# A seventh place in a weight ring, paid for with GpSimd's DMA scratch

## The chip, the cores and the metric

The kernel runs on 1 core of one Trainium2 chip, in one launch. The metric is the device time of that launch in microseconds, the median of the runs. Before the change three runs gave 1022.01 us (1019.27 to 1023.16).

## What is computed

One inference step of a small hybrid diffusion backbone in float32: two streams (a context of 128 tokens, a latent grid of 128 tokens), width 1024, two layers. Layer 0 mixes tokens with HGRN2 beside grouped-query attention ("even"), layer 1 with multi-scale retention ("odd"). Each layer ends with a hierarchical mixture of experts: a group is chosen, then two of its eight experts, 32 experts in all.

```python
def hier_moe(h, w_group, b_group, w_expert, b_expert, w_gate, w_up, w_down):
    ...
    g_prob = jax.nn.softmax(xf @ w_group.astype(F32) + b_group.astype(F32), axis=-1)
    p_grp, g_idx = lax.top_k(g_prob, 1)
    ...
    act = jax.nn.silu(jnp.einsum('td,edf->tef', x, w_gate)) * jnp.einsum('td,edf->tef', x, w_up)
    act = act * combine[..., None].astype(act.dtype)
    y = jnp.einsum('tef,efd->td', act, w_down)
...
    for l in range(DEPTH):
        mc = ada_mod(c_ctx[None], mod_w[l], mod_b[l])
        ms = ada_mod(c, mod_w[l], mod_b[l])
        hc = modulate(rms_norm(xc, norm1_g[l]), mc[0], mc[1])
        ...
        xc = xc + (mc[2] * oc.astype(F32)).astype(xc.dtype)
        ...
        hc = modulate(rms_norm(xc, norm2_g[l]), mc[3], mc[4])
        ...
        xc = xc + (mc[5] * hier_moe(hc, *moe_args).astype(F32)).astype(xc.dtype)
```

Every weight of all 32 experts of both layers is read once, together with the modulation, projection and mixer weights.

## The kernel before

All large weights go through one stream, `STREAM`, of 147 loads of 2 MB each (16 KB in each of 128 partitions). The order is written out in `weight_stream`: four modulation blocks, the even projections with more modulation blocks between them, two loads of `even_out`, 48 MoE loads of layer 0, twelve `odd_in`, two states, four `odd_out`, and 48 MoE loads of layer 1. SyncE issues them in that order, from lines 578 (all but the experts) and 658 (experts, in two pieces of 1 MB), 645 for the last experts' down weights in four pieces.

The loads land in a ring of `RING` = 6 places of 16 KB per partition. The loop from line 149 deals them to places in turn; for each load it notes its place (`SLOT_OF`) and which earlier load last had that place (`BEFORE`). SyncE waits before an issue until TensorE has used that earlier load (`used`, a semaphore that TensorE raises once per load, in stream order):

```python
if BEFORE[n] is not None:
    sp.wait_ge(used, BEFORE[n] + 1)
sp.dma_start(dst, src).then_inc(landed[SLOT_OF[n]], 16)
```

TensorE waits for `landed` of the place before it multiplies (`arrived`). SyncE works through its list in order, so everything behind a wait waits too.

The MoE part of a layer is eight laps (`LAPS`) of six loads: gate, up and down weights of four experts. Laps 0 and 5 are done as two wide steps, in which two experts at a time take 64 columns of tokens each; the six others as one step with four experts of 32 columns each. Lap 0 has fixed experts and can be loaded ahead of the routing; from lap 1 on the experts come in an order by load that VectorE computes, and SyncE waits for it once per layer (`order_ready`, line 652). Two spare places in scratch memory (`SPARE`, with `HT` and `E` for the second) take the first two loads of lap 1.

In the odd mixer, three pairs of `odd_in` loads are multiplied by a seven-product scheme, for which VectorE adds blocks of weights; `SUMS` are two ring places that hold such sums for a while, and the other loads there go round the four left.

GpSimd has a DMA queue of its own. At the start it issues the router weights of layer 0 (`router_weights`, lines 678 and 680), small parameters, the HGRN norm and the states (lines 713 and 716). Then it stores modulation rows to a table in memory (`store_rows`, line 701) and, when all are stored and the mixer is done, reads six of them back, each broadcast over 128 partitions (`spread`, line 707): the gates, gains and shifts of both streams, 512 KB each. The shifts go to `E`. VectorE needs gains and shifts for the normalized input of the experts (`scale_h`, line 1841, in `mixer_end`). After the six come the router weights of layer 1 and two last gates (line 710). VectorE multiplies the router weights `RW` into `RWG` (lines 1790 and 1801).

The DMA scratch of GpSimd's queue is not named before: the build reserves 16 KB of each partition.

Of the kernel before, what the change touches and what calls it, by code (L numbers as in the profile page):

```python
# [16 lines left out]
KT = D // P  # L17
# [9 lines left out]
NG, EG = 4, 8  # L27
NE = NG * EG
# [3 lines left out]
NFIXED, NWIDE = 4, 4  # L32
NSORT = NE - NFIXED
REST_ROUNDS = -(-(S * P - NARROW) // WIDE)
RING = 6
SLOT = 4096
MB = 6
BIG = 1.0e30
# [35 lines left out]
LAPS = laps()  # L74
# [23 lines left out]
def weight_stream():  # L98

    items = [("mod", 0, b, q) for b in (1, 0) for q in (0, 1)]  # L100
    late = list(MOD_LATE)
    for i, c in enumerate(EVEN_ORDER):
        items.append(("even_in", c))
        if i:
            l, b = late.pop(0)
            items += [("mod", l, b, 0), ("mod", l, b, 1)]
    items += [("mod", l, b, q) for l, b in late for q in (0, 1)]
    items += [("even_out", q) for q in range(2)]
    items += [("moe", 0, lap, j) for lap in range(len(LAPS)) for j in range(RING)]
    items += [("odd_in", c) for c in ODD_ORDER]  # L110
    items += [("state", d) for d in range(2)]
    items += [("odd_out", q) for q in range(4)]
    items += [("moe", 1, lap, j) for lap in range(len(LAPS)) for j in range(RING)]
    return items


# [16 lines left out]
AT = {item: n for n, item in enumerate(STREAM)}  # L133
# [11 lines left out]
_ring, _last, _level = 0, {}, {}  # L145
# [2 lines left out]
_turn = list(range(RING))  # L148
for _n, _item in enumerate(STREAM):
    if _item == ("odd_in", ODD_FIRST):  # L150
        _a = [SLOT_OF[AT[("moe", 0, len(LAPS) - 1, _j)]] for _j in range(RING)]
        SUMS = _a[4:]
        _turn, _ring = _a[:4], 0
    elif _item == ("odd_in", 7):
        _turn, _ring = [_a[3], _a[0], _a[4], _a[5], _a[1], _a[2]], 0
        for _x in SUMS:
            _last[_x] = AT[("odd_in", ODD_PAIRS[-1][1])]
    if _item[0] == "moe" and _item[2] == 1 and _item[3] < SPARE:
        _slot = RING + _item[3]
    else:  # L160
        _slot = _turn[_ring % len(_turn)]
        _ring += 1
    SLOT_OF.append(_slot)
    BEFORE.append(_last.get(_slot))
    _last[_slot] = _n
    _level[_slot] = _level.get(_slot, 0) + 16 * PARTS[_n]
    LEVEL.append(_level[_slot])


def backbone(nc, A, O, MROW):  # L170
    ctx = ExitStack()
    with ctx:
# [382 lines left out]
        def _(sp):  # L555
# [58 lines left out]
            while n < len(STREAM):  # L614
                if STREAM[n][0] != "moe":
                    load(n)
                    n += 1
                    continue
                l = STREAM[n][1]
                for lap, (kind, who) in enumerate(LAPS):  # L620
                    if lap == 1:
                        sp.wait_ge(order_ready, 2 * l + 1)
                    if lap == len(LAPS) - 1:
                        sp.wait_ge(count_ready, l + 1)
                        most = sp.value_load(CNT[0:1, 0:1], min_val=0, max_val=S * P)
                        with sp.If(most > 0):
                            ov = OV[l]
                            sp.wait_ge(used, AT[("moe", l, lap, 0)])
                            with sp.Fori(0, REST_ROUNDS) as r:
                                with sp.Fori(0, NPAIR) as p:  # L630
                                    for m in range(3):
                                        sp.wait_ge(ov["used"], (r * NPAIR + p) * 3 + 1)
                                        src = expert_source(l, m, p)
                                        dst = ring[:, m, :].rearrange("p (a b) -> p a b", b=src.shape[2])
                                        sp.dma_start(dst, src).then_inc(ov[f"in{m}"], 16)
                            sp.wait_ge(ov["used"], REST_ROUNDS * NPAIR * 3 + 1)
                    ids = {}
                    for j in range(RING):
                        m, first = (j // 2, 2 * (j % 2)) if kind == "quad" else (j % 3, 2 * (j // 3))
                        if BEFORE[n] is not None:  # L640
                            sp.wait_ge(used, BEFORE[n] + 1)
                        if split_down(STREAM[n]):
                            for u in range(4):
                                at = SLOT // 4 * u
                                sp.dma_start(ring[:, SLOT_OF[n], at:at + SLOT // 4].rearrange("p (a b) -> p a b", a=1),  # L645
                                             down_rows(l, ids[u], j - 4)).then_inc(landed[SLOT_OF[n]], 16)
                            n += 1
                            continue
                        for u in range(2):
                            how, v = who[first + u]  # L650
                            if first + u not in ids:
                                ids[first + u] = v if how == "expert" else sp.value_load(  # L652
                                    ORDER[0:1, v:v + 1], min_val=NFIXED, max_val=NE - 1)
                            if u and SLOT_OF[n] == RING + 1:
                                sp.wait_ge(h_ready, 2 * l + 2)
                            src = one_expert(l, m, ids[first + u])
                            dst = piece(SLOT_OF[n], u)
                            sp.dma_start(dst.rearrange("p (a b) -> p a b", b=src.shape[2]), src)\  # L658
                                .then_inc(landed[SLOT_OF[n]], 16)
                        n += 1  # L660
# [14 lines left out]
        @block.gpsimd  # L675
        def _(pool):
            def router_weights(l):
                pool.dma_start(RW[:, :, NE:], A["moe_w_group"][l].rearrange("(k p) g -> p k g", k=KT))\
                    .then_inc(router_in, 16)
                pool.dma_start(RW[:, :, 0:NE], A["moe_w_expert"][l].rearrange("(k p) g -> p k g", k=KT))\  # L680
                    .then_inc(router_in, 16)

            router_weights(0)
            pool.dma_start(QNG[:, 0, :], A["attn_qn_g"][0].partition_broadcast(P)).then_inc(late_params_in, 16)
# [1066 lines left out]
        def _(dve):  # L1751
# [32 lines left out]

            def router_weights(l):

                dve.wait_ge(router_in, 32 * (l + 1))
                dve.wait_ge(cols_ready, 4 * l + 4)
                for s in range(S):
                    ins = V.tensor_tensor(RWG[:, s, :, :], RW[:, :, :],  # L1790
                                          bcast(COLS[:, l, COL_OF[4], s, :].unsqueeze(2), [P, KT, NG + NE]), ALU.mult)
                    if s == 0:
                        st.mark(ins)
                ins.then_inc(router_ready, 1)

            def router_shift(l):

                dve.wait_ge(router_in, 32 * (l + 1))
                dve.wait_ge(cols_ready, 4 * l + 4)
                for s in range(S):  # L1800
                    st.mark(V.tensor_tensor(RWG[:, s, :, :], RW[:, :, :],
# [695 lines left out]
            dve.wait_ge(ht_ready_a, 16)  # L2497
            dve.wait_ge(ht_ready_v, 16)
            token_sums()
            dve.wait_ge(used, AT[("moe", 0, len(LAPS) - 1, RING - 1)] + 1)  # L2500
            sums_b1(0)
            sums_diagonal(0)
            sums_b2(0)
# [168 lines left out]
```

## Time and profile before

| | |
|---|---|
| median of the runs | 1022.01 us (3 runs, 1019.27 to 1023.16) |
| profiled execution: span, first to last instruction | 1019.6 us |
| profiled execution: its own time | not listed apart; the span lies inside the runs' range |
| TensorE (PE) matmul busy | 898.4 us, 88% |
| VectorE (DVE), ScalarE (ACT) busy | 327.0 us, 193.8 us |
| bytes moved by DMA | 329.19 MB, mean 323 GB/s |
| of them SyncE's queue (q1) and GpSimd's (q0) | 313.44 MB and 13.35 MB |

The profile cuts the span into 40 slices of 25.5 us and prints for each the GB/s that DMA moved. The even mixer lies at 43 to 276 us, the MoE of layer 0 at 276 to 500, the odd mixer with its projection at 508 to 785, the MoE of layer 1 at 785 to 1010. "Busy" of PE includes time in which the matmuls run at the lower of the clock's two levels; PEclk is the granted share. A wait is put down to what ended it last.

### The profile page before, as it was taken

The numbers are of one execution on the slowest core, as the hardware profiler recorded it, in microseconds if no ns is written. First come the engines' busy times: TensorE is split into PE (matmuls) and PEld (weight loads), VectorE is DVE, ScalarE is ACT, GpSimd is POOL, SyncE is SP. The second block draws the span as 40 slices with busy tenths as digits, with TensorE's granted clock in tenths as the row PEclk, the third lists the DMA queues.
The fourth block names the chain that finished last, engine by engine and source line by source line (L and its number), as shares of the span: only waits on it lengthen the run. The fifth ranks groups of instructions, "written<-read, shape, count | busy, mean of one in ns | idle before, by whom it ended". The sixth has DMA issues, their size and how long they took to land.

```text
span 1019.6 us, 14120 instructions
## 1 busy us (share of the span) xinstructions
PE 898.4 (88%) x5911; PEld 516.0 (51%) x5911; DVE 327.0 (32%) x798; ACT 193.8 (19%) x367; POOL 34.3 (3%) x62
## 2 busy tenths in 40 slices
PE   1899999989699778997799999999996997799975
PEld 0686455654665444554444444444446654445542
DVE  2113246733722111120386814331028121111203
ACT  2122113331111000100340013543002111111102
POOL 3000000121000000000000000001000000000000
PEclk9799999999699998997999999999997998989989
DMA  9999978999497999999954455146835979999997
GB/s 309 402 355 375 355 263 308 399 416 381 184 365 293 422 421 421 419 420 418 393 190 164 166 210 202 41 166 247 347 134 231 373 292 422 420 421 420 421 418 310
DMA packets 74088, 329.19 MB, mean 323 GB/s; under 512 B 5772, under 2 KB 6148, under 8 KB 50212
## 3 DMA queue, kind: packets, MB, share of 16 engines
q1 hardware_dynamic: 69012, 313.44, 77.7%
q0 software_dynamic: 4400, 13.35, 3.6%
q10 hardware_dynamic: 608, 1.44, 0.4%
q8 instruction: 49, 0.80, 0.3%
q14 instruction: 19, 0.16, 0.0%
HBM read 322.11 MB, written 6.09 MB: 322 GB/s over the span
## 4 chain that ended last, share of the span: by engine, by line
PE 68%; DMA 22%; DVE 4%; SPq 3%; ACT 2%; issue 1%; POOL 0%; DVEq 0%; POOLq 0%; ACTq 0%
PE PS L773 66%; DMA ring<-in_moe_w_down 12%; DMA ring<-in_moe_w_gate 5%; DMA E<-mod_rows 2%; DMA ring<-in_mod_w 2%; SPq L645 1%; SPq L658 1%; ACT HT L1436 0%; SPq L652 0%; DVE H L1862 0%; PE PS L1352 0%; PE PS L1076 0%; DVE modrows L1892 0%; PE PS L1081 0%; ACT scratch L1408 0%
## 5 line engine op out<-in xcount | busy, mean ns | idle before, releaser
L773 PE MATMUL PS<-ring,scratch 128*32 128x256 f32 (+3 forms) x2592 | 298.7, 469 | 52.2 <-DMA ring<-in_moe_w_gate 36.6
L773 PEld LDWEIGHTS PS<-ring,scratch 128*32 128x32 f32 (+2 forms) x2592 | 145.5, 129 | 198.9 <-issue 155.2
L773 PE MATMUL PS<-ring,HT 128*128 128x512 f32 x432 | 190.5, 594 | 3.2 <-ACT HT L1436 1.7
L773 PEld LDWEIGHTS PS<-ring,HT 128*128 128x128 f32 x432 | 80.6, 190 | 99.4 <-issue 95.9
L773 PE MATMUL PS<-scratch 128*128 128x512 f32 (+3 forms) x480 | 115.1, 431 | 3.1 <-DVE scratch L2560 2.9
L773 PE MATMUL PS<-scratch,H 128*128 128x128 f32 x640 | 84.0, 288 | 3.3 <-DVE scratch L2263 3.3
L773 PEld LDWEIGHTS PS<-scratch,H 128*128 128x128 f32 x640 | 78.9, 201 | 10.7 <-issue 10.7
L773 PEld LDWEIGHTS PS<-scratch 128*128 128x128 f32 (+2 forms) x480 | 55.4, 187 | 56.1 <-issue 46.3
L2377 DVE TENSOR_TENSOR scratch<-PS,scratch 128x256 f32<-128x256 f32 x20 | 8.5, 425 | 193.6 <-ACT scratch L1616 193.6
L773 PE MATMUL PS<-ring,cpad 128*32 128x256 f32 x768 | 48.3, 407 | 15.2 <-DMA ring<-in_mod_w 15.2
L773 PE MATMUL PS<-ring,modrows 128*128 128x512 f32 x120 | 52.5, 592 | 0.0
L773 PE MATMUL PS<-HT,ring 128*128 128x256 f32 x192 | 45.0, 399 | 3.2 <-ACT HT L1436 3.2
L1616 ACT ACTIVATE scratch<-PS 128x256 f32<-128x256 f32 x20 | 7.7, 384 | 187.9 <-PE PS L773 187.9
L773 PEld LDWEIGHTS PS<-HT,ring 128*128 128x128 f32 x192 | 38.4, 201 | 9.5 <-ACT HT L1436 3.3
L773 PEld LDWEIGHTS PS<-ring,cpad 128*32 128x32 f32 x768 | 24.9, 116 | 33.7 <-issue 15.8
L773 PEld LDWEIGHTS PS<-ring,modrows 128*128 128x128 f32 x120 | 22.8, 190 | 28.7 <-issue 28.5
L2308 DVE COPY scratch<-PS 128x512 f32<-128x512 f32 x20 | 13.8, 691 | 67.7 <-PE PS L773 67.7
L1625 ACT ACTIVATE scratch<-PS 128x512 f32<-128x512 f32 x20 | 11.9, 597 | 110.3 <-PE PS L773 110.3
L1408 ACT ACTIVATE scratch<-X 128x1024 f32<-128x1024 f32 (+1 forms) x12 | 10.9, 909 | 77.6 <-DVE X L1836 72.3
L1603 ACT ACTIVATE scratch<-PS 128x512 f32<-128x512 f32 x20 | 11.9, 598 | 51.8 <-PE PS L773 51.8
L1835 DVE TENSOR_TENSOR scratch<-PS,scratch 128x1024 f32<-128x1024 f32 x2 | 2.4, 1224 | 59.8 <-PE PS L773 59.8
L2386 DVE COPY scratch<-PS 128x512 f32<-128x512 f32 x20 | 13.7, 686 | 24.2 <-PE PS L773 24.0
(312 smaller groups left out, 698.5 us busy)
## 6 DMA issues: line engine op xcount, KB each, us to landing
ring<-in_moe_w_up SPq DMA_DIRECT2D x64, 1024.0 KB, 18.6
ring<-in_moe_w_gate SPq DMA_DIRECT2D x56, 1024.0 KB, 16.9
ring<-in_moe_w_down SPq DMA_DIRECT2D x56, 1024.0 KB, 17.5
ring<-in_mod_w SPq DMA_DIRECT2D x24, 2048.0 KB, 15.6
ring<-in_odd_w_in SPq DMA_DIRECT2D x12, 2048.0 KB, 13.2
ring<-in_even_w_in SPq DMA_DIRECT2D x7, 2048.0 KB, 9.2
ring<-in_moe_w_down SPq DMA_DIRECT2D x16, 512.0 KB, 17.5
ring<-in_odd_w_out SPq DMA_DIRECT2D x4, 2048.0 KB, 7.7
```

The lines of the kernel that those rows point to most:

```text
L645: sp.dma_start(ring[:, SLOT_OF[n], at:at + SLOT // 4].rearrange("p (a b) -> p a b", a=1), down_rows(l, ids[u], j - 4)).then_inc(landed[SLO ...
L658: sp.dma_start(dst.rearrange("p (a b) -> p a b", b=src.shape[2]), src)\
L773: return nc.tensor.matmul(out, lhsT, rhs, start=start, stop=stop, skip_group_check=True, **kw)
L1408: A_(junk, x, SQUARE, accum_out=total).then_inc(sq_ready, 1)
L1603: return A_(XG[:, par, 4 * half:4 * half + 4, :].rearrange("p k t -> p (k t)"), PS[:, 4 + half, :], COPY)
L1616: A_(SILB, PS[:, 6, 0:FE], SILU).then_inc(silu_ready, 1)
L1625: A_(YG[:, 1, :], PS[:, 5, :], COPY).then_inc(yg1_ready, 1)
L1835: st.link(V.tensor_tensor(g, PS[:, 2 * s:2 * s + 2, :].rearrange("p b n -> p (b n)"), g, ALU.mult))
L2308: return V.tensor_copy(XG[:, par, 4 * half:4 * half + 4, :].rearrange("p k t -> p (k t)"), PS[:, 4 + half, :])
L2377: V.tensor_tensor(ACTB, PS[:, 6, FE:2 * FE], SILB, ALU.mult).then_inc(act_ready, 1)
L2386: V.tensor_copy(YG[:, 0, :], PS[:, 4, :]).then_inc(yg0_ready, 1)
```

## The change

The ring gets a seventh place. It takes the room that GpSimd's DMA scratch had: that is set to 1 KB (`POOL_RING`), 15 KB less per partition. A lap keeps six loads (`EACH`). The router weights, whose rows are short, are loaded by GpSimd in two halves of the contraction each, so VectorE waits for 64 instead of 32 on `router_in`. The loads are dealt to seven places in turn; at the odd mixer the turn is made of the place that the last lap did not use and the first four that it did, then of all seven.

```diff
-RING = 6
+RING = 7
+EACH = 6
+POOL_RING = 1024
...
-    items += [("moe", 0, lap, j) for lap in range(len(LAPS)) for j in range(RING)]
+    items += [("moe", 0, lap, j) for lap in range(len(LAPS)) for j in range(EACH)]
...
     if _item == ("odd_in", ODD_FIRST):
-        _a = [SLOT_OF[AT[("moe", 0, len(LAPS) - 1, _j)]] for _j in range(RING)]
+        _a = [SLOT_OF[AT[("moe", 0, len(LAPS) - 1, _j)]] for _j in range(EACH)]
         SUMS = _a[4:]
-        _turn, _ring = _a[:4], 0
+        _turn, _ring = [_x for _x in range(RING) if _x not in _a] + _a[:4], 0
     elif _item == ("odd_in", 7):
-        _turn, _ring = [_a[3], _a[0], _a[4], _a[5], _a[1], _a[2]], 0
+        _turn, _ring = _turn[2:] + _a[4:] + _turn[:2], 0
...
-                    for j in range(RING):
+                    for j in range(EACH):
...
             def router_weights(l):
-                pool.dma_start(RW[:, :, NE:], A["moe_w_group"][l].rearrange("(k p) g -> p k g", k=KT))\
-                    .then_inc(router_in, 16)
-                pool.dma_start(RW[:, :, 0:NE], A["moe_w_expert"][l].rearrange("(k p) g -> p k g", k=KT))\
-                    .then_inc(router_in, 16)
+                for cols, name in ((slice(NE, NE + NG), "moe_w_group"), (slice(0, NE), "moe_w_expert")):
+                    w = A[name][l].rearrange("(k p) g -> p k g", k=KT)
+                    for ks in (slice(0, KT // 2), slice(KT // 2, KT)):
+                        pool.dma_start(RW[:, ks, cols], w[:, ks, :]).then_inc(router_in, 16)
...
-                dve.wait_ge(router_in, 32 * (l + 1))
+                dve.wait_ge(router_in, 64 * (l + 1))
...
-    nc = bacc.Bacc("TRN2", target_bir_lowering=False, num_devices=1)
+    nc = bacc.Bacc("TRN2", target_bir_lowering=False, num_devices=1, dynamic_dma_scratch_size=POOL_RING)
```

The stream keeps its order. What moves is which earlier use releases a load. Run by hand, the dealing loop gives (a lap's loads numbered 0 to 5):

| load | place, and the load whose use it waits for, before | with the change |
|---|---|---|
| layer 0, lap 1, load 2 | 3, lap 0 load 0 | 4, second `even_out` |
| layer 0, lap 1, load 5 | 0, lap 0 load 3 | 0, lap 0 load 2 |
| layer 0, lap 2, load 3 | 4, lap 1 load 3 | 4, lap 1 load 2 |
| layer 0, lap 7, load 5 | 0, lap 6 load 5 | 1, lap 6 load 4 |
| layer 1, lap 1, load 2 | 3, lap 0 load 0 | 0, fourth `odd_out` |
| layer 1, lap 7, load 5 | 5, lap 6 load 5 | 4, lap 6 load 4 |

On SyncE the first load that waits for a place is the second modulation block behind the even projections instead of the first; from there on its rows read alike, with waits for other numbers. Before, at the start of the stream:

```order
L578 DMA ring<-in_mod_w 128x4x1024 x4
L578 DMA ring<-in_even_w_in 128x8x512
L612 DMA const<-in_consts 128x2182 [waits params_in]
L578 DMA ring<-in_even_w_in 128x8x512
L578 DMA ring<-in_mod_w 128x4x1024 [waits used] x2
L578 DMA ring<-in_even_w_in 128x8x512 [waits used]
```

And with the change:

```order
L580 DMA ring<-in_mod_w 128x4x1024 x4
L580 DMA ring<-in_even_w_in 128x8x512
L614 DMA const<-in_consts 128x2182 [waits params_in]
L580 DMA ring<-in_even_w_in 128x8x512
L580 DMA ring<-in_mod_w 128x4x1024
L580 DMA ring<-in_mod_w 128x4x1024 [waits used]
L580 DMA ring<-in_even_w_in 128x8x512 [waits used]
```

One load more goes out before the first wait for a use.

On GpSimd the rows around the six broadcasts of layer 0 (`scratch` and `E` from `mod_rows`) and the router weights of layer 1 behind them, with the change:

```order
L709 DMA scratch<-mod_rows 128x1024 [waits rows_out,mix_ready,state_out,out_sem]
L709 DMA scratch<-mod_rows 128x1024 x3
L709 DMA E<-mod_rows 128x1024 x2
L683 DMA RW<-in_moe_w_group 128x4x4 [waits router_ready]
L683 DMA RW<-in_moe_w_group 128x4x4
L683 DMA RW<-in_moe_w_expert 128x4x32 x2
L712 DMA modrows<-mod_rows 128x1024 [waits gate_in]
L712 DMA modrows<-mod_rows 128x1024
```

Before there was one row for each of the two router weights, with eight slices of the contraction in place of four; the same holds at the head of the queue, where the router weights of layer 0 stand in front of all else.

## Rows read from the trace of the kernel before

**Rows 1.** The page: span, GB/s in 40 slices, SyncE's weight queue.

```profile
span 1019.6 us, 14120 instructions
...
GB/s 309 402 355 375 355 263 308 399 416 381 184 365 293 422 421 421 419 420 418 393 190 164 166 210 202 41 166 247 347 134 231 373 292 422 420 421 420 421 418 310
...
q1 hardware_dynamic: 69012, 313.44, 77.7%
```

**Rows 2.** The page: the chain that ended last, its shares by line.

```profile
PE PS L773 66%; DMA ring<-in_moe_w_down 12%; DMA ring<-in_moe_w_gate 5%; DMA E<-mod_rows 2%; DMA ring<-in_mod_w 2%; SPq L645 1%; SPq L658 1%; ACT HT L1436 0%; SPq L652 0%; DVE H L1862 0%; PE PS L1352 0%; PE PS L1076 0%; DVE modrows L1892 0%; PE PS L1081 0%; ACT scratch L1408 0%
```

**Rows 3.** Windows: length, busy us of PE, PEld, DVE, ACT, POOL, clock, DMA share, GB/s.

```profile
282.00:330.00 48.00, 48.00 (x432) 28.75 (x432) 11.27 (x33) 6.39 (x15) 0.00 (x0) 1.00 0.84 328
340.00:480.00 140.00, 113.70 (x984) 69.23 (x986) 23.51 (x64) 12.39 (x29) 0.00 (x0) 0.90 1.01 420
500.00:700.00 200.00, 192.76 (x511) 90.69 (x510) 101.30 (x159) 62.71 (x104) 2.72 (x5) 0.99 0.48 175
780.00:834.00 54.00, 53.39 (x445) 35.93 (x445) 15.21 (x60) 8.06 (x17) 0.00 (x0) 0.97 0.84 328
850.00:980.00 130.00, 115.00 (x952) 65.65 (x948) 25.36 (x68) 15.77 (x35) 0.53 (x1) 0.95 1.01 421
```

**Rows 4.** Waits of SyncE's queue: total us, times, longest us.

```profile
SPq L578 <- PE PS L773: 330.8, 37, 52.0
SPq L658 <- PE PS L773: 282.2, 43, 22.5
...
SPq L652 <- DVE ORDER L2282: 31.6, 2, 17.3
```

**Rows 5.** Timeline of SyncE, 268 to 330 us: start, us, what it issues.

```profile
268.72 1.46 SPq L658 DMA_DIRECT2D scratch<-in_moe_w_gate  x2
...
279.83 4.27 SPq L658 DMA_DIRECT2D ring<-in_moe_w_up  x4
...
302.52 9.70 SPq L658 DMA_DIRECT2D ring<-in_moe_w_gate  x4
320.43 1.99 SPq L658 DMA_DIRECT2D ring<-in_moe_w_up  x4
328.22 1.77 SPq L658 DMA_DIRECT2D ring<-in_moe_w_down  x4
```

**Rows 6.** Timeline of TensorE: start, us, what; idle before it and who ended it.

```profile
353.92 6.54 PE L773 MATMUL PS<-ring,scratch 128*32 128x256 f32 x64 [6.30 <-DMA ring<-in_moe_w_gate]
...
707.63 55.20 PE L773 MATMUL PS<-ring,scratch 128*128 128x512 f32 x128 [0.69 <-ACT scratch L1739]
...
1005.42 1.92 PE L773 MATMUL PS<-ring,scratch 128*32 128x512 f32 x16 [0.93 <-DMA ring<-in_moe_w_down]
```

**Rows 7.** The chain in order of time, around 224 us: start, us, what.

```profile
224.30 24.47 DMA E<-mod_rows
248.79 2.00 DVE H L1841
```

**Rows 8.** Timeline of GpSimd's queue: issues, and the idle time before them.

```profile
8.48 1.52 POOL L716 DMA_DIRECT2D scratch<-in_state_hgrn  x2
78.25 1.20 POOL L701 DMA_DIRECT2D mod_rows<-modrows  x2 [68.25 <-DVE modrows L1767]
...
221.65 2.14 POOL L707 DMA_DIRECT2D scratch<-mod_rows  x4 [9.23 <-ACT HT L1592]
...
514.05 0.53 POOL L753 DMA_DIRECT2D H<-in_ret_gn_g  x1 [274.90 <-ACT HT L1436]
```

**Rows 9.** The router weights' tile, whole run: readers, and issue to landing.

```profile
L1801 DVE TENSOR_TENSOR RWG<-RW,COLS x4: 451/452/454, 214.9 to 445.9; 128x288 f32<-128x288 f32 x4
...
DMA to landing us min/median/max: 5.5/8.8/13.4
```

**Rows 10.** Scratch tile, 221 to 223 us: the four first broadcasts, layer 0.

```profile
DMA to landing us min/median/max: 8.1/11.4/14.6
```

**Rows 11.** E tile, 707 to 713 us: the two last broadcasts, layer 1.

```profile
DMA to landing us min/median/max: 18.8/20.8/22.7
```

More of the change, by code:

```diff
@@ L112, in weight_stream @@
     items += [("odd_out", q) for q in range(4)]
-    items += [("moe", 1, lap, j) for lap in range(len(LAPS)) for j in range(RING)]
+    items += [("moe", 1, lap, j) for lap in range(len(LAPS)) for j in range(EACH)]
     return items
@@ L1796, in router_shift @@
             def router_shift(l):
-                dve.wait_ge(router_in, 32 * (l + 1))
+                dve.wait_ge(router_in, 64 * (l + 1))
                 dve.wait_ge(cols_ready, 4 * l + 4)
@@ L2499, in _ @@
             token_sums()
-            dve.wait_ge(used, AT[("moe", 0, len(LAPS) - 1, RING - 1)] + 1)
+            dve.wait_ge(used, AT[("moe", 0, len(LAPS) - 1, EACH - 1)] + 1)
             sums_b1(0)
```

## The prediction

> **What bounds the kernel now.** I read the page's slices and queues first, then the chain of waits, then a table of windows by stage, and last SyncE's own waits and issues in order of time.
>
> The slices show a DMA share that is not high throughout: at 420 GB/s in two long stretches, 160 to 250 GB/s and less in between [rows 1]. The chain puts two thirds on TensorE's matmuls, and of the rest nearly all on transfers of MoE weights into the ring [rows 2]. The windows say which stage is limited by what [rows 3]. From 340 to 480 us and from 850 to 980 us, late in the two MoE layers, DMA runs at a share of 1.01 and 420 to 421 GB/s without a pause, while TensorE is busy 113.70 of 140 us and 115.00 of 130 us: these stretches end when the last weight has arrived. From 500 to 700 us, in the odd mixer, TensorE is busy 192.76 of 200 us and DMA runs at 175 GB/s: more prefetch can buy nothing there by itself. In between lie the openings of the two MoE layers, 282 to 330 and 780 to 834 us: TensorE is full, 48.00 of 48 and 53.39 of 54 us, and DMA moves 328 GB/s, though everything that it leaves undone there is waited for later.
>
> Why does DMA pause in an opening? SyncE's queue waits for TensorE, to get a place back (330.8 us in 37 waits at the line of the other loads, 282.2 us in 43 at that of the MoE loads), and twice, 31.6 us in all, for the expert order [rows 4]. The issues in order of time show it [rows 5]: after the order wait two spare-place loads go out at 268.72 us and later, the next load only at 279.83, when TensorE has used the first item of lap 0; then 302.52, 320.43, 328.22. The result is seen at TensorE [rows 6]: it waits 6.30 us for a gate load at 353.92, and in both layers the last expert's down weights come last (1005.42 us in layer 1, after a wait of 0.93 us).
>
> **Part 1: the seventh place.** A load of the ring waits for the use of the item seven loads back where it was six (the table of the change). Every item is 2 x 1024 KB, 2.097 MB. Where DMA never pauses, at 420 GB/s, that is 2.097 / 0.420 = 4.99 us.
>
> In the opening of layer 0, DMA leaves 48 x (1 - 328/420) = 10.5 us unused, in layer 1 54 x (1 - 328/420) = 11.8 us [rows 3]. The third load of lap 1 no longer waits for TensorE's first step but finds a place that even_out left, so it follows the spare loads without a pause; from there on every load is released by a use one item earlier. At the last pause, before the issue at 328.22 us, DMA is then one item further, and no more than one, since the place holds one. From there DMA does not pause until the layer ends, so its last item lands one item's time earlier: -4.99 us. TensorE does not become the bound instead: it sits idle for 26.3 of the 140 us after 340, and needs 5.0 of them. In layer 1 the same: -4.99 us, TensorE idle for 15.0 of 130 us. The ends for each term: nothing at all (if the pauses merely move) and 10.5 or 11.8 us (if every pause went). I take one item, since the rule of release gives it and the row of the steady stretch prices it. The two add up: what layer 0 saves only shifts the odd mixer, which TensorE sets, to an earlier start and DMA, at 175 GB/s there, has time to fill the ring again before layer 1 opens.
>
> The Trainium skill, page "DMA: Bandwidth & Descriptors", section "Where 436 GB/s comes from", says that loads from HBM are held at about 358 GB/s per core. By that an item would take an estimated 5.86 us, and the two gains together 11.7 us. The rows of 130 and 140 us at 420 GB/s disagree, and the measurement decides.
>
> What is late next: the same stream. TensorE still waits in laps 2 to 7, only 5 us less.
>
> **Part 2: GpSimd's small DMA scratch.** It can only make GpSimd's transfers wait for one another. Where does that reach the chain? At one place: the six broadcasts of 512 KB (gate, gain, shift) issued from 221.65 us [rows 8]. The chain waits for the last from 224.30 for 24.47 us, to 248.77, and VectorE starts on it at 248.79 [rows 7]. So each us by which the last of the six lands later is a us on the end, and an earlier landing could give back at most about the 2.00 us of that instruction. In layer 1 the last two land 18.8 and 22.7 us after their issue, which lies before 713 us [rows 11], under output-projection matmuls that run from 707.63 for 55.20 us [rows 6]: at least 27 us of cover. I take 0 for layer 0: the six are already in flight together, and the load stream beside them is the same, since both its issues and its progress are one item ahead. Bounds from the nearest rows: in layer 1 the last lands 22.7 us after issue where it is 24.5 here, so -1.8 us; the other end is one transfer at a time, below.
>
> The Trainium skill, page "DMA: Bandwidth & Descriptors", sections "Terms" and "The descriptor swizzle", gives a descriptor as 16 bytes and a 1 MiB transfer to 128 partitions as 9 of them per engine and direction; by that 1 KB holds an estimated 64, and the six, if cut likewise, need 54. No run here shows it yet.
>
> **Part 3: router weights in two pieces each.** Two more transfers per layer on GpSimd's queue, and possibly one after another. Layer 0: queued behind them are nine small parameter loads, hgrn_norm and the two state loads; before, these two were issued from 8.48 us on, and then the queue idles 68.25 us, until its first store at 78.25 [rows 8]. A router load takes 5.5 to 13.4 us to land, median 8.8 [rows 9]. Four in turn are 22 to 54 us, and two state loads behind them as much as two more, so the queue is free between 33 and 80 us, by the median at 53: before 78.25, but for the worst end, which costs 2 us. VectorE first reads the router weights at 214.9 us, long after. Layer 1: issued behind the six broadcasts, read last at 445.9 us [rows 9], and behind them only the two last-gate loads, after which the queue idles 274.90 us to 514.05 [rows 8]: four times 13.4 us is covered. Cost 0. The start could even gain a little, as GpSimd's transfers, spread over more time, take less from the first weights (the first slice moves 309 GB/s, the second 402 [rows 1]): two state loads of 256 KB put off are 0.52 MB, at 402 GB/s 1.3 us. I take 0, since what is put off is carried before the next weights are due, and keep 1.3 us as the end.
>
> The new places of the odd loads change which sums share a place; TensorE's stretch there stands as it is: 0. VectorE's higher thresholds for the router semaphore cost nothing.
>
> **Sum.** -4.99 - 4.99 + 0 + 0 = -10.0 us. The profiled execution has a span of 1019.6 us; the median of the runs is 1022.0, so 2.4 us lie around the span or between executions. Span 1009.6, time 1012.0 us.
>
> **Rivals.**
> 1. *One of the two gains is lost*, because the six broadcasts of layer 0 land about 5 us later in a denser stream, or the pause in one opening only moves. For it: the landing is on the chain without slack. Against: SyncE's backlog is the same, one item on. 1022.0 - 5.0 = 1017.0 us.
> 2. *No gain*: the place is there, but DMA pauses for the expert order, 31.6 us in all, and not for places. For it: the longest pause of each layer is that one. Against: the four issues behind it. 1022.0 us.
> 3. *Slower: GpSimd's scratch holds one transfer at a time.* The first of the four scratch broadcasts needs 8.1 us to land even when it leads [rows 10]; six in turn are 48.6 us, from 221.65 to 270.3 instead of 248.8: +21.5, in layer 1 48.6 us, still under the 55.20 us of matmuls. Net +11.5: 1033.5 us. It decides from the point where the sixth lands after 248.8 + 10 = 258.8 us. Against: the change splits only the router loads, whose pieces are many small runs, and leaves the broadcasts whole.
> 4. *More per place*: were the late stretches slower, a place would be worth more: at the 328 GB/s of the openings [rows 3] 6.39 us each, so 1022.0 - 12.8 = 1009.2 us. The rows at 420 speak against it. By the Trainium skill's 358 GB/s (the page and section named in part 1) an estimate is 1010.3 us.
>
> **How the numbers follow.** About 0.5%, 5.1 us, is what a measurement of this kernel can tell from no change. Forecast 0.79, rival 1 0.08, rival 2 0.06, rival 3 0.05, rival 4 0.02. The forecast's own range is 1012.0 with 1.8 us for the broadcasts, 1.3 us at the start and the 1.2 to 2.7 us by which the runs shown lie around their median (1019.27 to 1023.16), which do not all fall together: about 1008.5 to 1015.5. It reaches to rival 1 at 1017.0; with rival 4 inside, 0.89 is held. Faster by over 0.5% (below 1016.9): forecast, rival 4 and half of rival 1, 0.85; within 0.5%: the other half and rival 2, 0.10; slower: 0.05.
>
> **What would show each step.** Right: SyncE issues the third load of lap 1 straight after the spare loads, at 271 to 274 us and not at 280; the opening windows of both layers move one item more, about 328 + 2097/48 = 372 GB/s; the 6.30 us wait of rows 6 shrinks by most of 5 us; the last matmuls that wait for down weights come 5 us earlier in layer 0 and 10 us earlier in layer 1 (about 995.4); the sixth broadcast lands within 2 us of 24.47. Wrong: pauses of the same length in the openings (rival 2), or a chain that waits for the broadcast past 251 us (rivals 1, 3). Wrong in part 3: a first store of GpSimd later than 78.25 us.

## The result, and the profile after

Median 1003.89 us (4 runs, 1001.79 to 1007.43) against 1021.55 us for the kernel before on the same chip (4 runs, 1019.27 to 1023.16): a ratio of 0.9839, 95% interval 0.9816 to 0.9861. The kernel is faster, by 17.7 us where 10.0 were predicted, and the time lies below the range. The profiled execution has a span of 1001.6 us and a time of 1003.46 us.

The page of the changed kernel, the lines that answer to [rows 1, 2]:

```profile
span 1001.6 us, 14124 instructions
...
GB/s 343 387 401 403 385 299 312 398 419 262 257 422 325 421 420 421 421 419 416 389 208 168 168 255 164 42 168 265 341 128 144 422 324 423 419 420 421 421 418 307
...
q1 hardware_dynamic: 69012, 313.44, 78.5%
...
PE PS L775 66%; DMA ring<-in_moe_w_down 13%; DMA ring<-in_mod_w 3%; DMA ring<-in_moe_w_gate 3%; DMA E<-mod_rows 2%; SPq L647 2%; SPq L660 0%; ACT HT L1438 0%; DVE H L1856 0%; DVE H L1864 0%; PE PS L1354 0%; PE PS L1078 0%; DVE X L1879 0%; DVE modrows L1894 0%; PE PS L1083 0%
```

The same bytes, the same bounds on the chain. Two things differ: the first slice moves 343 GB/s where it moved 309, and the slices of the MoE openings are fuller.

Windows of the changed kernel, the five stages of [rows 3] moved to where they now lie (length, busy us of PE, PEld, DVE, ACT, POOL, clock, DMA share, GB/s):

```profile
274.00:322.00 48.00, 48.00 (x436) 28.60 (x436) 11.27 (x33) 6.39 (x15) 0.00 (x0) 1.00 0.91 371
330.00:470.00 140.00, 117.88 (x1009) 69.25 (x1002) 23.84 (x65) 12.77 (x30) 0.00 (x0) 0.90 1.01 420
488.00:688.00 200.00, 193.22 (x512) 90.91 (x513) 100.43 (x158) 62.54 (x104) 2.71 (x5) 0.99 0.50 182
768.00:822.00 54.00, 53.39 (x451) 35.31 (x453) 14.95 (x59) 8.05 (x17) 0.00 (x0) 0.98 0.91 371
834.00:964.00 130.00, 116.27 (x1008) 67.41 (x996) 25.73 (x69) 15.85 (x36) 0.54 (x1) 0.97 1.01 420
```

Both openings move 371 GB/s instead of 328. The prediction had 372: one item more in 48 us. The late stretches stay at 420, a pause nowhere, and TensorE is a few us busier in them.

SyncE's issues, which answer to [rows 5] (start, us, what):

```profile
260.86 1.46 SPq L660 DMA_DIRECT2D scratch<-in_moe_w_gate  x2
263.08 0.33 SPq L660 DMA_DIRECT2D HT<-in_moe_w_gate  x1
264.18 0.34 SPq L660 DMA_DIRECT2D E<-in_moe_w_gate  x1
265.01 7.49 SPq L660 DMA_DIRECT2D ring<-in_moe_w_up  x4
274.75 8.62 SPq L660 DMA_DIRECT2D ring<-in_moe_w_down  x4
```

The third load of lap 1 goes out at 265.01 us, straight behind the two spare loads, while the first expert matmul comes only at 267.59. Before, it stood until 279.83, after TensorE's first use. That is the step on which part 1 rested. (The 271 to 274 us that were said for it counted from the stretch's old place in the span; it now begins 7.9 us earlier, at 260.86 for 268.72.)

TensorE, the row that answers to the 353.92 of [rows 6], and the last down weights:

```profile
341.21 6.47 PE L775 MATMUL PS<-ring,scratch 128*32 128x256 f32 x64 [3.12 <-DMA ring<-in_moe_w_gate]
...
987.45 1.92 PE L775 MATMUL PS<-ring,scratch 128*32 128x512 f32 x16 [0.94 <-DMA ring<-in_moe_w_down]
```

The wait for that gate load falls from 6.30 to 3.12 us, less than the "most of 5 us" that I had put there. The last down weights come 18.0 us earlier instead of 10: whatever is missing from my sum is already there at the end of the last layer.

Where in the span does it come from? From single instructions of both traces, in us:

| stretch | before | after | difference |
|---|---|---|---|
| start to the first matmul on HT (even mixer) | 42.9 | 37.9 | -5.0 |
| to the first expert matmul of layer 0 | 233.2 | 229.7 | -3.5 |
| to the end of its last down projection | 220.8 | 216.3 | -4.5 |
| odd mixer and routing, to the first expert matmul of layer 1 | 288.7 | 288.7 | 0.0 |
| to the end of its last down projection | 221.8 | 216.8 | -5.0 |

The two MoE layers give 4.5 and 5.0, as predicted. What I had not seen are the start and the 3.5 us in the even mixer. TensorE's first rows in the changed kernel (start, us, what, idle before; those of the kernel before stand under e12):

```profile
12.29 3.64 PE L775 MATMUL PS<-ring,cpad 128*32 128x256 f32 x32 [5.62 <-DMA ring<-in_mod_w]
19.55 3.45 PE L775 MATMUL PS<-ring,cpad 128*32 128x256 f32 x32 [3.62 <-DMA ring<-in_mod_w]
...
31.56 1.93 PE L775 MATMUL PS<-ring,cpad 128*32 128x256 f32 x32 [2.58 <-DMA ring<-in_mod_w]
...
37.94 8.23 PE L775 MATMUL PS<-HT,ring 128*128 128x256 f32 x25 [3.20 <-ACT HT L1438]
```

GpSimd's queue in the changed kernel, which answers to [rows 8] (start, us, what, idle before it):

```profile
1.28 0.88 POOL L683 DMA_DIRECT2D RW<-in_moe_w_group  x1 [0.83 <-POOLq L2660]
6.47 0.78 POOL L683 DMA_DIRECT2D RW<-in_moe_w_group  x1 [4.31 <-issue]
12.38 0.75 POOL L683 DMA_DIRECT2D RW<-in_moe_w_expert  x1 [5.12 <-issue]
19.41 0.76 POOL L683 DMA_DIRECT2D RW<-in_moe_w_expert  x1 [6.28 <-issue]
...
41.80 0.76 POOL L718 DMA_DIRECT2D scratch<-in_state_hgrn  x1 [6.02 <-issue]
72.86 1.19 POOL L703 DMA_DIRECT2D mod_rows<-modrows  x2 [30.30 <-DVE modrows L1769]
...
216.15 2.13 POOL L709 DMA_DIRECT2D scratch<-mod_rows  x4 [9.19 <-ACT HT L1594]
218.27 1.11 POOL L709 DMA_DIRECT2D E<-mod_rows  x2
243.25 0.78 POOL L683 DMA_DIRECT2D RW<-in_moe_w_group  x1 [23.87 <-issue]
```

With 1 KB of scratch the router pieces go out one after another, with waits of 4.31 to 6.28 us between them, and the last state load leaves at 41.80 us where both had left by 10.0 [rows 8]. The six broadcasts go out together, without a pause; the router pieces of layer 1 behind them wait, the first for 23.87 us. The last of the six, in the chain in order of time:

```profile
218.85 24.00 DMA E<-mod_rows
242.88 2.03 DVE H L1843
```

24.00 us where it was 24.47 [rows 7]. So the small scratch does hold transfers back, but not the ones that I feared for.

### The profile page after: what moved, and what is told of

Its sections match the earlier page's. It is cut to its first block, busy times and chain, and to the rows that moved or that the text cites. A ratio compares the mean times of both kernels' runs of the same rounds, so it can differ in the third digit from the quotient of the medians.

```text
span 1001.6 us, 14124 instructions
## 1 busy us (share of the span) xinstructions
PE 891.3 (89%) x5911; PEld 509.3 (51%) x5911; DVE 327.4 (33%) x798; ACT 193.8 (19%) x367; POOL 36.8 (4%) x66
## 4 chain that ended last, share of the span: by engine, by line
PE 68%; DMA 21%; DVE 5%; SPq 3%; ACT 2%; issue 1%; POOL 0%; DVEq 0%; POOLq 0%; ACTq 0%
PE PS L775 66%; DMA ring<-in_moe_w_down 13%; DMA ring<-in_mod_w 3%; DMA ring<-in_moe_w_gate 3%; DMA E<-mod_rows 2%; SPq L647 2%; SPq L660 0%; ACT HT L1438 0%; DVE H L1856 0%; DVE H L1864 0%; PE PS L1354 0%; PE PS L1078 0%; DVE X L1879 0%; DVE modrows L1894 0%; PE PS L1083 0%
## 5 line engine op out<-in xcount | busy, mean ns | idle before, releaser
L775 PEld LDWEIGHTS PS<-ring,scratch 128*32 128x32 f32 (+2 forms) x2592 | 143.4, 128 | 191.6 <-issue 147.8
## 6 DMA issues: line engine op xcount, KB each, us to landing
ring<-in_even_w_in SPq DMA_DIRECT2D x7, 2048.0 KB, 21.8
```

The costliest lines, as they stand in the source:

```text
L775: return nc.tensor.matmul(out, lhsT, rhs, start=start, stop=stop, skip_group_check=True, **kw)
```

## The experiments

All medians beside runs of the kernel before on the same chip (1021.90, 1021.97 and 1021.43 us in the three groups: e1 to e4, e5 to e8, e10 to e13).

### What the scratch and the split do at the start: e1 to e4

**e1**: the kernel before with the small scratch and the split router weights, but six places.

```diff
...
+                    for ks in (slice(0, KT // 2), slice(KT // 2, KT)):
+                        pool.dma_start(RW[:, ks, cols], w[:, ks, :]).then_inc(router_in, 16)
...
-                dve.wait_ge(router_in, 32 * (l + 1))
+                dve.wait_ge(router_in, 64 * (l + 1))
...
-    nc = bacc.Bacc("TRN2", target_bir_lowering=False, num_devices=1)
+    nc = bacc.Bacc("TRN2", target_bir_lowering=False, num_devices=1, dynamic_dma_scratch_size=1024)
```

> Six places as before, but GpSimd's scratch of 1 KB and the router weights in two pieces. Theory A (the start gains because GpSimd's first loads go out one after another and leave the first 30 us to the modulation weights): the first matmuls on HT start near 38 us instead of 42.9, MoE of layer 0 opens 5 to 8.5 us earlier, nothing more after that: 1013 to 1017 us. Rival B (the start gains because the seventh place frees SyncE's queue): first HT matmuls at 42.9 us, total 1020 to 1023 us. Rival C (the small scratch delays something later that the place then pays for): slower than 1022 us.

1014.05 us, ratio 0.9939 (0.9920 to 0.9958). The first matmul on HT is at 38.3 us, as in the changed kernel; the two MoE layers take 220.8 and 222.1 us, as before the change. So the gain at the start belongs to GpSimd's side of the change, not to the place, and the step from e1 to the changed kernel, 1014.05 to 1003.89, is the place: 10.2 us. By the medians GpSimd's side alone is worth 7.85 us (6.2 by the ratio), of which the profile shows 4.6 at the start. (The place without the small scratch was not tried: the change takes its room from there.)

**e4**: the split alone, with the old scratch.

```diff
...
+                    for ks in (slice(0, KT // 2), slice(KT // 2, KT)):
+                        pool.dma_start(RW[:, ks, cols], w[:, ks, :]).then_inc(router_in, 16)
...
-                dve.wait_ge(router_in, 32 * (l + 1))
+                dve.wait_ge(router_in, 64 * (l + 1))
```

> The kernel before with nothing but the router weights in two pieces each. Theory A: the pieces alone pace nothing, since 16 KB of scratch holds them all: first HT matmuls at 42.9 us within 0.7 us, total 1020 to 1023 us. Rival D (shorter transfers by themselves are cheaper): HT earlier by 3 us or more.

1021.14 us, 0.9989 (0.9978 to 1.0001); first matmul on HT at 43.8 us. The split by itself gives nothing; it is the size of the scratch that acts. (The small scratch with whole router weights was not run.)

**e2** and **e3**: the old scratch, whole router weights, six places. In e2 GpSimd issues the router weights only when TensorE has used the fourth modulation load; in e3 it issues them first and holds back all its other first loads.

```diff
-            router_weights(0)
             pool.dma_start(QNG[:, 0, :], ...
...
+            pool.wait_ge(used, 4)
+            router_weights(0)
```

```diff
             router_weights(0)
+            pool.wait_ge(used, 4)
             pool.dma_start(QNG[:, 0, :], ...
```

> The kernel before (six places, 16 KB of scratch), with GpSimd's router weights of layer 0 put behind its other first loads and a wait for the first four loads' use. Theory A1 (of GpSimd's first loads the router weights cost the start, by the number of their short runs, 288 KB): first HT matmuls at 38 to 39.5 us, total 1014 to 1018 us. Rival A2 (bytes count, not runs: 0.29 of 1.46 MB): 0.29 MB at 400 GB/s is 0.7 us, first HT matmuls at 42.2 us, total 1021 us.

> The kernel before, with the router weights first as they were and all of GpSimd's other first loads behind a wait for the first four loads' use. Theory A1 (short runs of the router weights cost the start): first HT matmuls at 41.5 us or later, total 1020 to 1022 us. Rival A2 (bytes: 1.17 of 1.46 MB): 2.9 us earlier, HT at 40 us, total 1019 us or less.

e2: 1018.46 us, 0.9969 (0.9955 to 0.9983), first matmul on HT at 40.6. e3: 1015.98 us, 0.9938 (0.9916 to 0.9959), at 37.3. The router weights of layer 0, with their short runs, are not the main cost: holding back only them gives 2.3 us at the start, holding back all the others 5.6. Together that is near the 7.5 us of e12 below, which holds back both. For its bytes, though, the router part costs the most: it is 0.15 MB (the 288 KB expected are both layers' weights), the rest 1.17 MB. Counting bytes is too small for either: at the 400 GB/s of those windows 0.4 and 2.9 us. These starts are from single profiles: between kernels with the same first loads they spread from 41.8 to 42.9 us with the old scratch (the kernel before, e6, e8) and from 37.9 to 39.2 with the small one (the change twice, e1, e7, e13).

Nearer comes the time that the queue takes from the DMA engines. The DMA view of the first 20 us (packets, MB, share of 16 engines), for the kernel before:

```profile
q1 hardware_dynamic: 1253, 3.24, 45.6%
q0 software_dynamic: 636, 1.32, 28.8%
```

for the changed kernel:

```profile
q1 hardware_dynamic: 1789, 5.37, 72.6%
q0 software_dynamic: 96, 0.08, 2.6%
```

and for e3:

```profile
q1 hardware_dynamic: 1724, 5.11, 70.5%
q0 software_dynamic: 80, 0.15, 3.8%
```

GpSimd's 1.32 MB are 23% of the 5.70 MB moved, but take 28.8% of the engines' time: 21.8% for each MB, where the weight stream pays 14.1. 28.8% of 20 us is 5.8 us; with the change it is 2.6%, 0.5 us. The difference is 5.2 us. It belongs beside the second modulation load, the last that TensorE waits for in the kernel before: its matmuls start at 19.55 us instead of 25.97, 6.4 us earlier. Of these some 1.4 us are lost again (5.0 are left at the first matmul on HT), as TensorE now waits 2.58 us for the fourth load, while GpSimd's transfers that were put off come in (0.54 MB by 31.5 us); in e5 below, which holds those back as well, that wait is 1.18 us. That 5.2 and 5.0 lie so close is thus in part luck.

At the second load the account by engine time makes 5.0 us for e3 (measured 5.3, start at 20.66), 0.7 for e2 (1.18 MB and 25.5% left; measured 2.5, start at 23.48) and 5.8 for e12, where nothing of GpSimd's is left in the stretch (measured 7.2, start at 18.73). It gives most of the gain where most of the queue's bytes are put off, and is too small each time, by 0.3 to 1.8 us. What the rest is, no run shows.

### Is more to be had, and is the small scratch needed: e5, e11, e12

**e5** and **e11** (the same edit twice): the change, with all of GpSimd's first loads behind the fourth modulation load. **e12**: the same wait in the kernel before, with its 16 KB scratch and six places.

```diff
+            pool.wait_ge(used, 4)
             router_weights(0)
             pool.dma_start(QNG[:, 0, :], ...
```

> The changed kernel, with all of GpSimd's first loads behind a wait for the use of the first four modulation loads. Theory A (what GpSimd's first loads take from the stream before the fourth modulation load has landed delays the start): the fourth lands near 29 us instead of 31.5, first HT matmuls at 35 to 36 us instead of 37.9, total 1001 to 1002 us against 1003.9 of the changed kernel. Rival: GpSimd's loads, one after another from 33 us, end near 80 us, later than its first store at 72.9, and the modulation rows become late on the chain: total 1004 us or more.

> The change, with all of GpSimd's first loads held until TensorE has used the fourth modulation load, timed in five rounds. Theory P (what counts at the start is how little of GpSimd's traffic lies beside the first four modulation loads): the fourth lands at about 28.9 us instead of 31.5, the first matmul on HT is at 35.3 instead of 37.9, so the time is 2.6 us under that of the changed kernel beside it, 1001.3. Rival Q (the 1 KB scratch already took all that there is, or GpSimd's later first store, 73.87 us, gives it back): within 1 us of the changed kernel, 1003 to 1005.

> The kernel before (six places, 16 KB of scratch, router weights whole), with all of GpSimd's first loads held until TensorE has used the fourth modulation load. Theory P: the small scratch matters at the start only since it puts these loads off, so a wait does the same with the old scratch: the fourth modulation load lands at about 29 us instead of 36.2, first matmul on HT at 35.4 instead of 42.9, so 7.5 us less at the start, and 1014.5; with the router logits of layer 0 at the upper clock level as well (2.8 instead of 5.2 us for 24 of them) 1011.5. Rival R (the start gain needs the small scratch itself, as with the old one all released transfers crowd the loads that follow, the even projections): what is gained at the first four loads is lost by the logits, 1019 to 1022.

e5: 1002.44 us (998.59 to 1004.73, 4 runs), 0.9820 (0.9796 to 0.9844). e11: 1000.29 us (999.39 to 1005.26, 5 runs), 0.9813 (0.9790 to 0.9837). The changed kernel beside e11 (e10, below) has 1005.09. First matmul on HT at 35.3 and 36.0 us. Over the nine runs of each, which are not all from one chip, the median is 1001.05 against 1004.33, so 3.3 us less, where 2.6 were expected; the ranges overlap, so the sign is likely and the size is not settled. It is the fastest version that was run.

e12: 1013.84 us, 0.9926 (0.9909 to 0.9943). TensorE's first rows in e12 (start, us, what, idle before):

```profile
18.73 2.45 PE L774 MATMUL PS<-ring,cpad 128*32 128x256 f32 x32 [2.76 <-DMA ring<-in_mod_w]
...
28.98 1.93 PE L774 MATMUL PS<-ring,cpad 128*32 128x256 f32 x32 [0.73 <-DMA ring<-in_mod_w]
...
35.36 10.99 PE L774 MATMUL PS<-HT,ring 128*128 128x256 f32 x38 [3.20 <-ACT HT L1437]
```

and in the kernel before:

```profile
18.57 3.47 PE L773 MATMUL PS<-ring,cpad 128*32 128x256 f32 x32 [11.27 <-DMA ring<-in_mod_w]
25.97 3.64 PE L773 MATMUL PS<-ring,cpad 128*32 128x256 f32 x32 [3.94 <-DMA ring<-in_mod_w]
...
34.80 3.66 PE L773 MATMUL PS<-ring,cpad 128*32 128x256 f32 x64
...
42.90 3.35 PE L773 MATMUL PS<-HT,ring 128*128 128x256 f32 x7 [3.20 <-ACT HT L1436]
```

One wait does what the small scratch does: 7.5 us at the start, where the small scratch gives 4.6 to 5.0, and 7.6 in the median, about as much as e1 (7.85). The theory that the start needs the small scratch falls, and nothing is given back at the even projections: from the first matmul on HT to the first expert matmul e12 takes 232.8 us, the kernel before 233.2. (GpSimd's late loads push its first store in e5 to 73.87 us only, against 72.86 with the change.)

### Is each layer's gain its own: e10 and e13

**e10** is the changed kernel once more. **e13** is the change, but the experts of layer 1 go round six places.

```diff
+    elif _item == ("moe", 1, 0, 0):
+        _k = _ring % len(_turn)
+        _turn, _ring = (_turn[_k:] + _turn[:_k])[1:], 0
```

> The changed kernel itself, once more, as the yardstick of the three runs beside it. Both theories: 1003.9 us (1001.8 to 1007.4 so far), span about 1001.6, first matmul on HT at 37.9 us.

> The change, but the experts of layer 1 go round six of the seven places (the oldest is left unused from lap 0 of layer 1 on); everything else as changed. Theory (each MoE layer gives one item's time of its own): first expert matmul to last down projection is 215.7 us in layer 0 as with the change, and 221.2 instead of 216.2 in layer 1, so 5.0 us more than the changed kernel: 1008.9. Rival (the head start is carried over, so that one layer's place gives both): under 1 us more, 1004 to 1005; or both are lost, 1014.

e10: 1005.09 us (1003.53 to 1006.25), 0.9832 (0.9815 to 0.9849). e13: 1009.14 us, 0.9889 (0.9865 to 0.9913), 4.05 above e10 where 5.0 were expected, with runs that spread from 1006.53 to 1013.96. The trace is sharper: from the first expert matmul to the end of the last down projection 216.0 us in layer 0 and 221.8 in layer 1, where e10 has 215.7 and 216.8. Each layer gives its own item, and they add.

### The 3.5 us between the start and the experts: e6, e7, e8

The rows of the 24 router-logit matmuls of layer 0 are the largest single difference there. In the kernel before:

```profile
253.99 5.18 PE L773 MATMUL PS<-RWG,HT 128*128 128x36 f32 x24
```

in the changed kernel:

```profile
248.03 2.77 PE L775 MATMUL PS<-RWG,HT 128*128 128x36 f32 x24
```

The same work in about half the time. Windows over these matmuls, before the change:

```profile
254.00:259.00 5.00, 5.00 (x25) 5.00 (x24) 3.07 (x4) 2.50 (x5) 0.00 (x0) 0.50 0.50 211
```

and after:

```profile
248.00:250.70 2.70, 2.70 (x26) 2.68 (x24) 2.70 (x2) 2.62 (x5) 0.76 (x1) 1.00 0.10 24
```

The granted clock is 0.50, the lower level (1.2 GHz), in the one and 1.00 (2.4 GHz) in the other. In both TensorE has just waited for the normalized input (1.61 and 1.22 us); in the one the clock fell at 253.8 us, as the matmuls began, in the other at 251.4, when they were done. Is this the change's doing? Three runs try it.

**e6**: the kernel before, with five matmuls on the identity, whose result nobody reads, ahead of that wait. **e7**: the change, with those five, twelve more behind the logits and four behind the mask sums. **e8**: the kernel before, with the router weights of layer 1 held back until the normalized input is there, as the small scratch happens to do.

```diff
                 pe.wait_ge(x_ready, 2 * n + 1)
                 turn_stream(0, X)
+                for _ in range(5):
+                    matmul(PS[:, 6, 0:P], ident, ident, True, True)
```

```diff
             pool.wait_ge(router_ready, 2)
+            pool.wait_ge(norm_in, 64)
             router_weights(1)
```

> The kernel before, with five matmuls of the identity in the gap of 1.61 us in which TensorE waits between the first stream's transposes and the second's, in each layer. Theory K (in the kernel before TensorE's granted clock falls to the lower level at 253.8 us, before the router logits of layer 0 have run, because TensorE stood idle just before; that alone is the 2.4 us by which 24 logit matmuls take 5.18 us and not 2.77): the logits of layer 0 take about 2.8 us, layer 0's experts open 2.4 to 3 us earlier after the first HT matmuls (230 to 231 us instead of 233.2), total 1018.5 to 1020 us. Rival L (the logits are slow for another reason): no change, 1021 to 1023 us.

> The changed kernel with the same fill and twelve and four more such matmuls while TensorE waits for the router's masks and ranks, in both layers. Theory K: TensorE stays at the upper level, the 32 gather matmuls ahead of the first expert step take about 3.9 us instead of 5.7 and 5.8, and both openings come some 2 us earlier: 999 to 1001 us. Rival M (the weight stream, which waits for the expert order, sets the layer and not the gathers): the pauses of the stream in the openings shrink, and the total stays at 1003 to 1005 us.

> The kernel before, with GpSimd's router weights of layer 1, and the two last gates behind them, held until the four gain and shift broadcasts have landed. In both kernels with 1 KB of scratch these transfers came after the broadcasts, and the router logits of layer 0 ran fast. Theory N (the transfers behind the broadcasts delay the last broadcast by 0.3 to 0.7 us, and that lengthens TensorE's idle gap so that the clock falls ahead of the logits): the last broadcast lands 24.0 to 24.3 us after its issue, the logits take 2.8 us, total 1018.5 to 1020 us. Rival O (the difference comes from the phase of the clock alone): logits slow or fast as it falls, landing unchanged at 24.5 to 25 us, total 1020 to 1023 us.

e6: 1018.76 us, 0.9978 (0.9966 to 0.9990); the 24 matmuls take 2.94 us. The logits at the upper level are worth 2 to 3 us (3.2 between the medians, 2.2 by the ratio), so the clock is a real price here. e7: 1003.51 us, 0.9822 (0.9803 to 0.9841), as the change without it: the logits already ran at the upper level (2.77 us), and the fills behind them did not reach the 32 gathers, 5.64 us long with the clock at 0.64 in their window with and without the fills. Whether the gathers would gain from the upper level is therefore open. e8: 1020.68 us, 0.9993 (0.9976 to 1.0011). In its profiled execution two signs of theory N came: the last broadcast landed 24.29 us after its issue, and the logits took 2.83 us. The median shows no gain, so the theory is not borne out by the time.

A second profile of the changed kernel, that of e10, has the slow logits too:

```profile
247.62 5.18 PE L775 MATMUL PS<-RWG,HT 128*128 128x36 f32 x24
```

5.18 us, as before the change. Its clock fell at 247.5 us, and its first expert matmul comes at 269.77 us where the first profile had 267.59. So where the fall lands differs from execution to execution of the same kernel, and up to 3 us of a comparison of two single profiles can be a draw.

Over all profiles it does not look like an even draw. With 16 KB of scratch and neither filler matmuls nor the wait of e8 (the kernel before, e2, e3, e4, e12) the 24 logits take 5.17 or 5.18 us in all five. With 1 KB and no filler (the change twice, e1, e5, e11, e13) they take 2.77 to 3.23 us in five of six. In the first five the last broadcast lands 24.47 to 25.02 us after its issue, and TensorE waits 1.61 to 2.14 us ahead of the logits; in the six it is 23.70 to 24.29 us and 0.90 to 1.48. The small scratch puts off the router weights of layer 1, as the wait of e8 does. So the change probably has a hand in the clock here; this is argued from single profiles, no median shows it by itself, and it stays open.

## Why the prediction was wrong

**Part 1, the seventh place: borne out, by mechanism and size.** One item per layer, 4.99 us each. Measured 4.5 and 5.0 between the profiles, 10.2 from e1 to the changed kernel, and e13 takes one of the two away alone. SyncE's pause went where the rule of release said; [rows 3] priced it. By the Trainium skill's 358 GB/s (page "DMA: Bandwidth & Descriptors", section "Where 436 GB/s comes from") the two would be an estimated 11.7 us; the trace disagrees, as the late stretches ran at 420 GB/s again, which gives 10.0. Rivals 1 (one gain lost), 2 (none) and 4 (more per place) are out. One sign missed its size: the 6.30 us wait fell by 3.2 us, not by most of 5.

**Part 2, the broadcasts: borne out.** 24.00 us against 24.47, term 0. Rival 3 (one transfer at a time) is out: the six were issued between 216.15 and 219.38 us without a wait. By the Trainium skill's figures (page "DMA: Bandwidth & Descriptors", sections "Terms" and "The descriptor swizzle") 1 KB holds an estimated 64 descriptors, of which the six need 54. The trace agrees in that the six go out together. The next router piece waits until 243.25, when the last of the six has landed (242.88), though the four to scratch had landed by 236; why it waits for all six, no run shows.

**The steps that failed: "It can only make GpSimd's transfers wait for one another. Where does that reach the chain? At one place", and in part 3 "two state loads of 256 KB put off are 0.52 MB, at 402 GB/s 1.3 us. I take 0, since what is put off is carried before the next weights are due".** It reaches the chain at a second place, and there the waiting is a gain. In the first 20 us nearly everything on GpSimd's queue ran beside the first four modulation loads, for the first two of which TensorE sits idle (11.27 and 3.94 us before the change). e1, e4 and e12 show it: the small scratch with the split gives the gain at the start without the place, the split alone does not, and one wait on GpSimd gives it with the old scratch. The right row was in the trace of before: GpSimd's queue at 28.8% of the DMA engines in that stretch, 5.8 us. I counted only the two state loads, 0.52 MB, where 1.24 of 1.32 MB were put off past that stretch; I priced them by bytes at the stream's rate, where they took 1.5 times as much engine time per byte, and even the price by engine time came out too small in e2, e3 and e12; and I set the term to nothing on the ground that DMA catches up, though the very loads beside these transfers are the ones that TensorE waits for. So the term of the start, taken at 0 with an end of 1.3, measured 5.0 (profiles), and e12, which gets it by a wait alone, 7.5.

**What remains.** 10.2 by the place and 5.0 at the start are 15.2 of the 17.7 us between the medians. The other 2.5 lie on GpSimd's side of the change, since e1, without the place, gains 7.85 with 4.6 at its start. By the second profile of the changed kernel the account is: start -4.6, even mixer -1.8, experts -5.1 and -5.0, odd mixer +1.2, together, but for rounding, the -15.2 by which its span (1004.4) is shorter. By the first it is -18.0: 1.8 us more in the even mixer, where the clock at the router logits differs, and 1.2 in the odd mixer. The clock had no place in the prediction at all; e6 shows that it is worth 2 to 3 us, e10 that one cannot count on it, and how much of it the change sets is open.

**Part 3 otherwise** went as written: the queue is free at about 42.6 us (33 to 80 was said, 53 by the median), and the first store comes at 72.86, earlier than the 78.25 of [rows 8] since all that it waits for is earlier.

## What to carry to other kernels

Small transfers beside a stream cost more here than their bytes at the stream's rate, and more even than the engine time of their queue: read the queues' shares for the window in which the first weights are waited for, take the queue's share as the least, and hold back what is not needed yet (one wait on GpSimd was worth 7.6 us here, about as much as the small scratch). Where a resource is cut so that transfers wait, look for whom they make way as well as for who waits for them. A place more in the ring was worth one item's time here in each stage that DMA ends after a pause, and no more.

## What the hardware showed that I had not expected

- GpSimd's 1.32 MB of small first loads took 28.8% of the 16 DMA engines for 20 us, 1.5 times the time per byte of the 2 MB weight loads beside them.
- With 1 KB of scratch four router pieces went out at 1.28, 6.47, 12.38 and 19.41 us, after waits of 4.3 to 6.3 us (2.2 to 6.7 us from issue to landing, over both layers); the small parameter loads behind them went out about 0.5 us apart, but for one wait of 3.67 us.
- Behind a wait of 1.22 or 1.28 us TensorE's granted clock fell from 1.00 to 0.50 as the 24 router logits began in one execution, and only after them in another of the same kernel: 5.18 or 2.77 us for the same matmuls.
